# Fixed division of the weight split between ScalarE and VectorE in a hybrid attention and ConvFFN layer

### What is the reference?

```
u = rms_norm(h, attn_norm)
gq, gk, gv, gg, ga, sq, sk, sv = split_cols(u @ w_in)
o_gla = gla_group(...)          # gated linear attention, 4 heads, decay from ga
o_swa = swa_sink_group(...)     # window of 128, 16 query and 2 key heads, rotary, sinks
h = h + concat(o_gla, o_swa) @ w_out
h = h + (silu(causal_conv3(rms_norm(h, ffn_norm) @ w_gate)) * (... @ w_up)) @ w_down
y = rms_norm(h, final_norm)
```

### Which lines change?

ScalarE makes the high part of every piece, VectorE every low part. GpSimd keeps its other work. The two lists and the two semaphores go. `swa_exp` for the second key head moves from steps 169 and 170 to 171 and 172, behind the second half of `swa_max`.

```diff
-HI_DVE_AT = [
-    (7, 0), (7, 2), (8, 0), (8, 2), (11, 2), (12, 0), (14, 0), (14, 2), (22, 2), (23, 0), (26, 0), (26, 2),
-    (27, 0), (28, 0), (29, 0), (30, 2), (32, 2), (33, 0), (34, 0), (36, 0), (37, 2), (38, 0), (39, 0),
-    (40, 0), (41, 2), (43, 2), (45, 0), (45, 2), (46, 0), (46, 2), (47, 2), (48, 0), (50, 0), (52, 0),
-    (55, 0)]
-LO_POOL_AT = [
-    (30, 0), (31, 0), (33, 0), (34, 0), (35, 2), (36, 2), (37, 0), (40, 0), (40, 2), (42, 0), (43, 2),
-    (44, 0), (44, 2), (45, 0), (47, 0), (47, 2)]
...
-S_MAX, S_EXP = ((136, 141), (169, 171)), ((142, 154), (169, 170))
+S_MAX, S_EXP = ((136, 141), (169, 171)), ((142, 154), (171, 172))
...
-    def hi_of(p):
-
-        if p in HI_DVE:
-            return hi_dve, HI_DVE.index(p) + 1
-        return hi_done, p + 1 - sum(q < p for q in HI_DVE) - sum(q < p for q in UNSPLIT)
+    def splits_to(p):
+
+        return p + 1 - sum(q < p for q in UNSPLIT)
 
     def wait_lo(eng, p):
 
-        by_pool = sum(q <= p for q in LO_POOL)
-        eng.wait_ge(lo_done, p + 1 - by_pool - sum(q <= p for q in UNSPLIT))
-        if by_pool:
-            eng.wait_ge(lo_pool, by_pool)
+        eng.wait_ge(lo_done, splits_to(p))
...
-            for q in splits_at(s):
-                if q in LO_POOL:
-                    split_lo(q)
...
             for q in splits_at(s):
-                if q not in HI_DVE:
-                    split_hi(q)
+                split_hi(q)
...
-            dve.wait_ge(*hi_of(p))
+            dve.wait_ge(hi_done, splits_to(p))
...
             for q in splits_at(s):
-                if q in HI_DVE:
-                    split_hi(q)
-                if q not in LO_POOL:
-                    split_lo(q)
+                split_lo(q)
```

More of the change, by code:

```diff
@@ L114 @@
     _free[PLACE[-1] if _w < W_WHOLE else (PLACE[-1][0], 0)] = _p + 1
-HI_DVE_AT = [
[4 rows of a table removed]
-LO_POOL_AT = [
-    (30, 0), (31, 0), (33, 0), (34, 0), (35, 2), (36, 2), (37, 0), (40, 0), (40, 2), (42, 0), (43, 2),
-    (44, 0), (44, 2), (45, 0), (47, 0), (47, 2)]
 UNSPLIT = {p for p, (w, _, _) in enumerate(PIECES) if w in DIRECT}
-HI_DVE = sorted(PIECE_AT[at] for at in HI_DVE_AT if at[0] not in DIRECT)
-LO_POOL = sorted(PIECE_AT[at] for at in LO_POOL_AT if at[0] not in DIRECT)
 FRONT = upto(W_SM)
@@ L354, in build @@
     hi_done, lo_done, w_used = sem("hi_done"), sem("lo_done"), sem("w_used")
-    hi_dve, lo_pool = sem("hi_dve"), sem("lo_pool")
     x_hi, x_lo, x_sq, sq_added = sem("x_hi"), sem("x_lo"), sem("x_sq"), sem("sq_added")
@@ L564, in _ @@
         step = stepper(pool, pool_step)
[L566 to L570, removed]
         pool.memset(wa[:, KT:KT + 2, :].bitcast(F32), 0.0).then_inc(set_ready, 1)
```

### Where does the old version spend its time?

How to read it: one execution, slowest core, us unless ns; L and a number is a source line. 1 busy time by engine, 2 the same in 40 slices (tenths; PEclk the granted TensorE clock), 3 DMA queues, 4 the chain that set the end, 5 groups by cost and what they waited for, 6 DMA issues and landing times.

```text
span 682.0 us, 6758 instructions; the slowest of 8 cores (673.5 to 682.0 us)
## 1 busy us (share of the span) xinstructions
PE 603.8 (89%) x2488; PEld 362.6 (53%) x2488; DVE 408.0 (60%) x457; ACT 318.7 (47%) x375; POOL 144.6 (21%) x94
## 2 busy tenths in 40 slices
PE   3999999999998898999988989796879798897974
PEld 2788733348995464445454545453354545454452
DVE  1996313053898999265647383746384754737385
ACT  2852052034474335255455554544263635554375
POOL 1672225612337612210101010101010100101012
PEclk9999999999999999999999999999899999898987
DMA  8945389989999879799999999999999999999931
GB/s 221 330 140 215 122 298 299 292 279 333 329 314 297 287 261 330 261 310 341 339 342 346 332 338 345 340 338 341 332 341 344 337 345 341 343 333 344 335 100 31
DMA packets 28863, 201.96 MB, mean 296 GB/s; under 512 B 3294, under 2 KB 3550, under 8 KB 4894
## 3 DMA queue, kind: packets, MB, share of 16 engines
q1 hardware_dynamic: 28496, 200.07, 87.4%
q0 software_dynamic: 256, 1.20, 0.7%
q10 hardware_dynamic: 80, 0.26, 0.2%
HBM read 201.00 MB, written 0.52 MB: 295 GB/s over the span
## 4 chain that ended last, share of the span: by engine, by line
PE 53%; DMA 18%; DVE 11%; issue 8%; ACT 7%; SPq 1%; POOL 1%; POOLq 0%; ACTq 0%; DVEq 0%
PE ps L1428 20%; DMA raw_sums<-ws 16%; PE ps L1327 5%; PE ps L1329 5%; PE ps L1328 5%; PE ps L1376 4%; PE ps L1388 4%; DVE wlo L990 4%; ACT whi L710 3%; PE ps L1438 2%; PE ps L1382 2%; DMA raw_own<-ws 2%; PE ps L1557 1%; ACT whi_extra L710 1%; DVE whi L985 1%
## 5 line engine op out<-in xcount | busy, mean ns | idle before, releaser
L990 DVE TENSOR_TENSOR wlo<-raw_own,whi 128x2048 fp32r<-128x2048 f32 (+2 forms) x59 | 99.7, 1702 | 87.8 <-ACT whi L710 87.6
L710 ACT ACTIVATE whi<-raw_own 128x2048 fp32r<-128x2048 f32 (+2 forms) x55 | 78.3, 1429 | 68.0 <-PE ps L1329 33.6
L660 POOL TENSOR_TENSOR silu<-silu,rstd_bcast 128x256 f32<-128x256 f32 x11 | 24.2, 2199 | 355.2 <-ACT silu L873 319.5
L1438 PE MATMUL ps<-whi,ub 128*128 128x512 f32 x116 | 50.4, 434 | 22.5 <-DVE wlo L990 22.5
L990 DVE TENSOR_TENSOR wlo_extra<-raw_own,whi_extra 128x2048 fp32r<-128x2048 f32 (+1 forms) x16 | 37.6, 2351 | 46.0 <-ACT whi_extra L710 46.0
L1446 PE MATMUL ps<-whi,hiddenT 128*128 128x512 f32 x120 | 51.7, 431 | 5.2 <-DVE wlo L990 3.5
L1438 PE MATMUL ps<-wlo,ub 128*128 128x512 f32 x116 | 47.6, 410 | 0.0
L1446 PE MATMUL ps<-wlo,hiddenT 128*128 128x512 f32 x120 | 47.4, 395 | 0.0
L1428 PE MATMUL ps<-raw_own,query_rows 128*66 128x512 f32 x104 | 46.9, 592 | 0.0
L1327 PE MATMUL ps<-uT_hi,whi 128*128 128x512 f32 (+1 forms) x96 | 35.2, 367 | 12.0 <-DVE wlo L990 12.0
L1438 PEld LDWEIGHTS ps<-whi,ub 128*128 128x128 f32 x116 | 22.9, 197 | 37.7 <-DVE wlo L990 32.4
(11 more groups left out here) (300 smaller groups left out, 1305.1 us busy)
## 6 DMA issues: line engine op xcount, KB each, us to landing
raw_own<-ws SPq DMA_DIRECT2D x84, 1024.0 KB, 16.5
raw_late<-ws SPq DMA_DIRECT2D x24, 1024.0 KB, 21.0
raw_decay<-ws SPq DMA_DIRECT2D x14, 1024.0 KB, 18.7
raw_sums<-ws SPq DMA_DIRECT2D x13, 1024.0 KB, 19.5
raw_scored<-ws SPq DMA_DIRECT2D x13, 1024.0 KB, 16.6
raw_gated<-ws SPq DMA_DIRECT2D x12, 1024.0 KB, 16.1
raw_mixed<-ws SPq DMA_DIRECT2D x10, 1024.0 KB, 16.2
raw_early<-ws SPq DMA_DIRECT2D x5, 1024.0 KB, 7.0
```

The source lines that it names most:

```text
L660: pool.tensor_tensor(sg[:, :, :], sg[:, :, :], rB2[:, 0:OWN].rearrange("p (o t) -> p o t", o=1) .broadcast_to([P, 4, OWN]), ALU.mult).then ...
L710: act.activation(piece(whi, p), piece(raw, p), ACT.Copy).then_inc(hi_done, 1)
L990: dve.tensor_tensor(piece(wlo, p), piece(raw, p), piece(whi, p).bitcast(F32), ALU.subtract).then_inc(lo_done, 1)
L1438: ins = pe.matmul(ps[1][:, :], ub[:, kt, :], part, start=first and n == 0, stop=last and n == 1, skip_group_check=True)
```

### What were the times without the change?

| | |
|---|---|
| median of 3 runs | 678.99 us (678.23 to 680.54) |
| profiled execution, its own time | 683.81 us |
| its span, slowest core (core 4) | 682.0 us |
| spans of the other cores | 673.5 to 679.9 us |
| busy on core 4: PE, DVE, ACT, POOL | 603.8, 408.0, 318.7, 144.6 us |
| moved by DMA | 201.96 MB, mean 296 GB/s |

### What happened to the run time?

Change in run time: -0.86%.

The kernel after takes 673.85 us in the median of 5 runs (673.51 to 675.92), the kernel before 678.99 (678.23 to 680.67): a ratio of 0.9914, 95% interval 0.9889 to 0.9939. The forecast was 674.4 us. In some executions the cores of a die run at a lower granted clock and the time is longer; every ratio here leaves those out. The profiled execution took 675.03 us; the span of its slowest core, core 2, is 673.2 us. Lines shift in the new kernel: high parts on ScalarE are L685 (L710 before), low parts on VectorE L958 (L990), exponentials L758 (L783), the three products L1292 to L1294 (L1327 to L1329), transposes L1305 (L1340).

The account below looks back on a forecast made before the run. Transfers bound the kernel from 297 us, keeping any shift of TensorE's FFN arrival; VectorE bounds 209 to 237 us. Gains 4.3 + 1.1 - 0.8 = 4.6 us turn the 678.99 us median into 674.4 us; range 669.5 to 681.5 us.

Parts of the forecast that it names:

- VectorE relieved: VectorE, 180 to 261 us: -22.8 casts, +17.0 subtractions, -4 stretching, together -10 us of 76; 21 to 23 us in 209 to 237.
- Slots 28 to 39: Attended stage: TensorE's turn at step 156 waits about 1.5 us, absorbed past `swa_scores(1)`; bounds 1.5 us late, 0.5 early.
- Slots 40 to 47: Step 165 turns 2.0 us earlier; new waits of 1.1 and 1.7 us at 45.2 and 46.0; slot 48 gains 4.3 us.
- The walk: Step-by-step timing of slots 40 to 47 from 213.2 us, clock loss not counted: slot 48 at 241.0, gain 4.3 us.
- Slots 48 to 55: TensorE runs through as before; ScalarE casts earlier at slot 55, so next `turn_h` comes 1.1 us sooner; bounds 0 and 1.5.
- Clock: The 2.46 us wait, said to cost 1.7 us of clock, goes; new waits lose half again, so 0.8 us is taken off.
- Sum: Whole kernel: 4.3 + 1.1 - 0.8 = 4.6 us gained, median 674.4 us, -0.7%.
- The loads follow: FFN end moves with TensorE's arrival; rival, loads don't follow: within 2 us of before, 677 to 681, chance 0.17.
- In the other direction without a limit: End of the kernel: a later TensorE arrival at the FFN delays it without limit, an earlier one gains up to about 12 us.
- VectorE is the bound from 209 to 237 us.: Before the FFN: VectorE busy 26.7 of 28 us, and TensorE's large waits (1.92, 2.46, 0.86 us) end with it.
- ScalarE becomes the bound: Rival, exponentials of both heads: high parts queue behind them; at 7.6 us late +3 us, 682; slower, chance 0.15.

Follow-up runs that it names:

- stall_late: The kernel after with nine useless float32 products of 512 columns on TensorE at slot 50, ahead of the FFN: median span 677.40 us against 670.00.
- exp_second: The kernel after with the second key head's exponentials at steps 174 and 180 instead of 171 and 172: 0.9875 of the time before.
- stall_ffn: The kernel after with 18 useless float32 products of 256 columns on TensorE in the sixth FFN block: ratio 0.9952, median span 3.75 us longer.
- lo_only: The kernel before with every low part on VectorE, which keeps its 24 casts: ratio to before 0.9909, repeated 0.9906.
- hi_only: The kernel before with every high part on ScalarE, second head's exponentials at steps 171 and 172, GpSimd keeping its 16 subtractions: ratio 0.9903.

### Why was the prediction right, and where its reasons were not?

- **VectorE relieved.** The stages give 10.3 us less (-10) and 22.56 us in the second (21 to 23), but that they agree is in part luck: the sum was made over the same work, and over equal work VectorE is busy 16.5 us less. The larger relief does not show in the time, since VectorE is then idle for 14 of 84.5 us. Rows that cross a stage's boundary were counted twice, so it is 16 casts and 13 subtractions and not 17 and 14. The low parts cost 14.6 us at plain prices and not 17.0, as 12 more of them fall between the marks, and the stretching besides the casts was 7.8 us (5.4 on low parts, 2.4 on the rest), not 4; its bounds were 0 and 8.
- **Slots 28 to 39.** Right. The wait at the turn of step 156 is there, 1.21 us for 1.5, and slot 40 starts 0.8 us later. It was taken as absorbed past `swa_scores(1)`, and is: on the profiled cores the product behind it starts 32.87 us after slot 32 and did so after 33.12 before.
- **Slots 40 to 47.** The turn of step 165 is 2.2 us earlier by the count from slot 32 (2.0), the first exponential of the second head 2.0 us (1.9 from 226.4 to 224.5), the waits at 45.2 and 46.0 are 0.82 and 1.40 us (1.1 and 1.7). The walk gave 4.3 us at slot 48; it is 4.9, as the two waits are 0.6 us shorter and the start 0.25 us earlier than walked.
- **Slots 48 to 55.** 1.0 us gained at slot 55 (1.1).
- **Clock.** The missed term: 0.8 us was taken off, and nothing was lost. The granted clock from 237 to 261 us is 1.00 and was 0.93 on core 4. That the wait of 2.46 us had brought this is not shown. Core 3 of the kernel before waits 2.40 us at the same place and keeps a clock of 1.00, first TensorE's row, then the stage:

```profile
234.26 0.44 PE L1327 MATMUL ps<-whi,mixT 128*66 128x512 f32 x1 [2.40 <-DVE wlo L990]
...
237.00:261.00 24.00, 22.93 (x134) 14.13 (x133) 23.76 (x16) 8.56 (x10) 2.15 (x2) 1.00 0.90 280
```

So do cores 2 and 7. These three reach the last `turn_h` at 92.4 us and the five with clocks of 0.93 to 0.98 in that stage at 93.3. By these rows the lower clock had cost about 0.9 us, not 1.7. Why it fell on five cores and not on three stays open.
- **Sum.** 4.9 + 1.0 = 5.9 us at the arrival for 4.3 + 1.1 - 0.8 = 4.6. Of the 1.3 us difference 0.8 is the clock and 0.6 the walk, less 0.1 at slot 55. The medians give 5.1 us, the ratio 0.86%, 5.8 us. That the medians lie within 0.6 us of the forecast is luck beside an error of 1.3 us at the arrival.
- **The loads follow.** Shown by `stall_late` and `exp_second`; the rival in which they don't is out. "In the other direction without a limit" was too simple: `stall_ffn` lost half of what was put in.
- **"VectorE is the bound from 209 to 237 us."** Its time was, its work was not. TensorE's large waits end with VectorE, but a busy share of 26.7 in 28 us held stretched instructions. `lo_only` keeps VectorE as full and gains 6.7 us. The prediction named stretching as an item of 4 us, and had the rest of it inside the 22.8 us of the casts: 16 casts took 23.4 us and take 13.1 where GpSimd is idle. In all it was 18.2 us, more than the whole relief.
- **ScalarE becomes the bound.** Its mechanism was at work, at nearly the walked size (2.2 us of waits for 2.8). The rule of the Trainium skill that speaks for VectorE in simple arithmetic (ScalarE: Activation LUTs, "Rules for kernel authors") holds for the price of one cast, 1.06 against 0.69 us, and not for this kernel's time, as `hi_only` at 0.9903 shows.

The two halves of the change do not add up. `hi_only` takes the casts' work from VectorE and leaves most of the stretching, and gains 7.5 us; `lo_only` adds work and ends the stretching, and gains 6.7. Together they give 5.9: VectorE is then idle for 14 of 84.5 us, and what is left are waits in the order of the programs. It has the low parts ahead of its maxima and high parts behind exponentials; `exp_second`, which spreads the latter, gains 7.8.

### What carries over to other kernels?

Before reading a busy engine as overloaded, compare the shortest and the longest duration of one form: an engine with casts of 0.68 and 2.88 us is waiting for somebody inside its instructions, and a helper that takes its work may be the cause. Compare busy time over equal work, not over fixed stretches of time. When an in-order engine gets work that others wait for, look at what in its program waits itself (here exponentials for maxima), and put the new work between, not behind; try the two halves of such a change alone, since they may be worth more than both.

### What did the runs show of the hardware that I had not expected?

- GpSimd is slowed in the meeting too: two useless subtractions of 128x512 values took 1.04 us each where least disturbed, 1.90 in the median and 3.57 at most. A VectorE subtraction of only 66x8 values took 2.38 us beside it (221.20 in `hi_only`).
- A float32 product of 512 columns counts as two instructions of 0.43 us (18 for 9, 7.89 us), one of 256 columns as two of 0.22 (36 for 18, 7.77 us).
